# Scatter-add of the experts' rows into the output, one behind the other

### Which function is being tuned?

```python
h = h + merged @ w_out[l]
hn = rmsnorm(h, norm_ffn_g[l]).reshape(B * L, D_MODEL)
...
for g in range(N_EXPERT_GROUPS):
    h1 = jnp.einsum('td,edf->tef', x2, w1[g])
    h3 = jnp.einsum('td,edf->tef', x2, w3[g])
    hh = jax.nn.silu(h1) * h3 * combine[:, g, :, None]
    y = y + jnp.einsum('tef,efd->td', hh, w2[g])
h = h + y_ffn.reshape(B, L, D_MODEL)
```

### What does the change do?

`y_rows`, its zeroing, the second table of destinations, the one-hot adds for experts 30 and 31 and the last reload, adds and stores are gone. SyncE stores `h2` into the output before the first scatter. All 32 experts then scatter with an adding DMA (`compute_op=ALU.add`) straight into the output, with the same row indices as the gather. Two scatters may now meet in a row, and so each waits until the one ahead has landed. All experts take the common path (`round_`), the last two as well.

```diff
-    y_rows = nc.dram_tensor("y_rows", [4 * SEQ, D // 2], F32).ap()
+    sum_rows = out[0].rearrange("t (h d) -> (t h) d", h=2)
...
-            sp.wait_ge(zeroed, 2)
-            for a in range(2 * SEQ // P):
-                sp.dma_start(y_rows[2 * P * a:2 * P * (a + 1), :].rearrange("(p h) d -> p (h d)", h=2),
-                             zero_rows[:, :]).then_inc(st_zero, 16)
...
             load_down(4, 4)
+            for i in range(NT):
+                sp.dma_start(out_rows[i], h2[:, i, :]).then_inc(st_out, 16)
...
             for b in range(ROWS):
-                sp.wait_ge(sca[b], 16 * MOVED)
-            for i in range(NT):
-                for k in range(2):
-                    r0 = 2 * (SEQ * k + P * i)
-                    sp.dma_start(yfin[:, i, k, :],
-                                 y_rows[r0:r0 + 2 * P, :].rearrange("(p h) d -> p (h d)", h=2)).then_inc(ld_y[i][k], 16)
...
-            sp.wait_ge(st_out, 16 * (NT + 1))
+                sp.wait_ge(sca[b], 16 * MOVES[b])
...
-            def scatter(e, col, b, n, scatters=None):
+            def scatter(e, col, b, n, scatters=None, prior=None):
+
                 pool.wait_ge(y_ev, e + 1)
+                if prior is not None:
+                    pool.wait_ge(sca[(b - 1) % ROWS], prior)
                 if scatters is not None:
                     pool.wait_ge(sca[b], scatters)
                 apart(pool)
-                pool.tensor_copy(ixs[b][:, :], idx[:, 1, bass.ds(col, 1)]).then_inc(chain_g, 1)
+                pool.tensor_copy(ixs[b][:, :], idx[:, bass.ds(col, 1)]).then_inc(chain_g, 1)
                 pool.wait_ge(chain_g, n)
                 apart(pool)
                 pool.indirect_dma_start(
-                    out=y_rows, out_offset=bass.IndirectOffsetOnAxis(ap=ixs[b][:, 0:1], axis=0),
-                    in_=ye[b][:, :], in_offset=None,
-                    bounds_check=last_result, oob_is_err=False).then_inc(sca[b], 16)
+                    out=sum_rows, out_offset=bass.IndirectOffsetOnAxis(ap=ixs[b][:, 0:1], axis=0),
+                    in_=ye[b][:, :], in_offset=None, compute_op=ALU.add,
+                    bounds_check=last_row, oob_is_err=False).then_inc(sca[b], 16)
...
             pool.sem_inc(chain_g, ROWS)
+            pool.wait_ge(st_out, 16 * NT)
             round_(0, 0, first=True)
             with pool.Fori(1, ROUNDS - 1) as r:
                 round_(r, r * RING)
             last_round(0, 0)
+            left_rows(0, 0)
...
-            for s in range(LEFT):
-                act.wait_ge(dn_done, ROUNDS * RING + s + 1)
-                act.activation(yl[s][0][:, :], ps[6 + s][:, :], ACT.Copy).then_inc(left_hi, 1)
-                if s < LEFT - 1:
-                    sigmoid(ROUNDS * RING + s + 1, s + 1)
+            round_(ROUNDS, ROUNDS * RING, n=LEFT)
...
-            with dve.If(fullest < CAP + 1):
-                step = Chain(dve, chain_y)
-                for i in range(2):
-                    first_result(i, step)
-                for i in range(NT):
-                    if i in (1, 2):
-                        first_result(i + 1, step)
-                    dve.wait_ge(sum_done, i + 1)
-                    for dh in range(2):
-                        half = h2[:, i, 512 * dh:512 * (dh + 1)]
-                        tt(half, half, ps[SUM_BANKS[i][dh]][:, :], ALU.add).then_inc(yf_ok, 1)
...
+            round_(ROUNDS, ROUNDS * RING, n=LEFT)
             pe.wait_ge(cnt_ok, 1)
             fullest = pe.value_load(cmaxi[0:1, 0:1], min_val=0, max_val=SEQ)
-
-            def down_left(s):
...
-            down_left(0)
-            up_products(1, 1, EXPERTS - 1, 16 * LOADS[1])
-            with pe.If(fullest < CAP + 1):
...
-                for i in range(NT):
-                    pe.wait_ge(ld_y[i][1], 16)
-                    for dh in range(2):
-                        last = mm(ps[SUM_BANKS[i][dh]][:, :], ident, yfin[:, i, 1, 512 * dh:512 * (dh + 1)],
-                                  start=False, stop=True)
-                    last.then_inc(sum_done, 1)
```

More of the change, by code:

```diff
@@ L60 @@
 MOVES = [len(range(b, EXPERTS, ROWS)) for b in range(ROWS)]
-MOVED = ROUNDS * RING // ROWS
-SUM_BANKS = ((0, 1), (2, 4), (6, 3), (5, 7))
 BRANCH_K = (4, 5, 6, 7, 0, 1, 2, 3)
@@ L68 @@
 C_VA = C_I8 + NE
[L69 to L73, removed]
+C_HALF = C_VA + 2 * NT
+C_END = C_HALF + 1
 NB = len(WINDOWS)
@@ L92, in constants @@
             c[:, C_VA + 2 * t + k] = 2 * (P * t + i) + 1
-            c[:, C_VB + 2 * t + k] = 2 * (P * t + i + SEQ * k) + 1
     c[:, C_HALF] = np.where(i < CAP, -1, 0)
-    c[:, C_FOLD:C_TOK] = i[:, None] % (P // 2) == np.arange(NG + EXPERTS)[None, :]
-    c[:, C_TOK:C_END] = 2 * i[None, :] + (i[:, None] >= CAP)
     b = np.zeros((P, 3, NB, P), np.float32)
@@ L152, in program @@
     ones = cst[:, C_ONE:C_ONE + P]
-    fold = cst[:, C_FOLD:C_TOK]
     small = [3.4375]
@@ L254, in program @@
     rank1 = sb("rank1", [P, 2 * NT, P], 43, F32R)
-    row_vals = sb("row_vals", [P, 2 * NT, 2, EXPERTS], 85.5, F32R)
-    rows_kept = sb("rows_kept", [P, 2 * NT, 2, EXPERTS], 60, F32R)
+    row_vals = sb("row_vals", [P, 2 * NT, EXPERTS], 85.5, F32R)
+    rows_kept = sb("rows_kept", [P, 2 * NT, EXPERTS], 60, F32R)
     vals = sb("vals", [P, 2 * NT, 4, EXPERTS], 56, F32R)
@@ L297, in program @@
     cmaxi = held("cmaxi", [P, 1], I32)
-    skip = held("skip", [P, 2, EXPERTS])
-    idx = held("idx", [P, 2, EXPERTS], U32)
+    skip = held("skip", [P, EXPERTS])
+    idx = held("idx", [P, EXPERTS], U32)
     gslot = held("gslot", [P, EXPERTS, 2])
@@ L318, in program @@
     w2s = [sb(f"w2s_{s}", [P, 2, D], at) for s, at in enumerate(w2s_at)]
[L320 to L326, removed]
     ps = [nc.alloc_psum_tensor(f"ps{b}", [P, 512], F32) for b in range(8)]
@@ L345, in program @@
     ld_dn = [sem(f"ld_dn{s}") for s in range(RING)]
-    ld_y = [[sem(f"ld_y{i}_{k}") for k in range(2)] for i in range(NT)]
     ld_half = sem("ld_half")
@@ L395, in program @@
     dn_done, y_ev = sem("dn_done"), sem("y_ev")
[L396 to L399, removed]
     passed = sem("passed")
@@ L490, in _ @@
                 if q == 0:
-                    sp.wait_ge(st_zero, 16 * (2 * SEQ // P))
                     sp.dma_start(land_e[0][:, :, :], wout[:, :, 0:512]).then_inc(ld_e[0], 16)
@@ L560, in _ @@
             for b in range(ROWS):
-                sp.wait_ge(sca[b], 16 * MOVED)
-            for i in range(NT):
-                for k in range(2):
-                    r0 = 2 * (SEQ * k + P * i)
-                    sp.dma_start(yfin[:, i, k, :],
-                                 y_rows[r0:r0 + 2 * P, :].rearrange("(p h) d -> p (h d)", h=2)).then_inc(ld_y[i][k], 16)
-            for i in range(NT - 1):
-                sp.wait_ge(yf_ok, 2 * i + 2)
-                sp.dma_start(out_rows[i], h2[:, i, :]).then_inc(st_out, 16)
-            for dh in range(2):
-                cols = slice(512 * dh, 512 * (dh + 1))
-                sp.wait_ge(yf_ok, 2 * NT - 1 + dh)
-                sp.dma_start(out_rows[NT - 1][:, cols], h2[:, NT - 1, cols]).then_inc(st_out, 16)
-            sp.wait_ge(st_out, 16 * (NT + 1))
+                sp.wait_ge(sca[b], 16 * MOVES[b])
         @block.gpsimd
@@ L588, in _ @@
             pool.tensor_tensor(wf_lo[:, :, :], wf[:, :, :], wf_hi[:, :, :].bitcast(F32), ALU.subtract).then_inc(wf_l, 1)
-            pool.wait_ge(mov_lo, 8)
-            pool.memset(zero_rows[:, :], 0.0).then_inc(zeroed, 1)
             def pair_v(cols):
@@ L607, in _ @@
                 pair_v(bass.ds(p * P, P))
-            last_row, last_result = pool.to_reg(2 * SEQ - 1), pool.to_reg(4 * SEQ - 1)
+            last_row = pool.to_reg(2 * SEQ - 1)
             def gather(col, b, n, gathers=None, turned=None):
@@ L616, in gather @@
                     apart(pool)
-                pool.tensor_copy(ixg[b][:, :], idx[:, 0, bass.ds(col, 1)]).then_inc(chain_g, 1)
+                pool.tensor_copy(ixg[b][:, :], idx[:, bass.ds(col, 1)]).then_inc(chain_g, 1)
                 pool.wait_ge(chain_g, n)
@@ L647, in round_ @@
                         k = k + 1
-                    scatter(e0 + s, r * RING + s, b, k, None if first and m == 0 else moved)
+                    c = (s - 1) % ROWS
+                    prior = blk * (16 * MOVES[c]) + (r * (16 * RING // ROWS) + 16 * ((s - 1) // ROWS + 1))
+                    scatter(e0 + s, r * RING + s, b, k, None if first and m == 0 else moved,
+                            None if first and s == 0 else prior)
             def last_round(e0, blk):
@@ L655, in left_rows @@
                     b, e = s % ROWS, ROUNDS * RING + s
-                    scatter(e0 + e, e, b, e0 * 2 + (EXPERTS + e + 1), blk * (16 * MOVES[b]) + 16 * (e // ROWS))
+                    scatter(e0 + e, e, b, e0 * 2 + (EXPERTS + e + 1), blk * (16 * MOVES[b]) + 16 * (e // ROWS),
+                            blk * (16 * MOVES[(b - 1) % ROWS]) + 16 * ((e - 1) // ROWS + 1))
             pool.wait_ge(tab_ok, 1)
-            pool.wait_ge(zeroed, 3)
```

(105 more changed lines are left out.)

### Where does the old version spend its time?

How to read it: one execution, slowest core, us unless ns; L and a number is a source line. 1 busy time by engine, 2 the same in 40 slices (tenths; PEclk the granted TensorE clock), 3 DMA queues, 4 the chain that set the end, 5 groups by cost and what they waited for, 6 DMA issues and landing times.

```text
span 662.9 us, 9516 instructions
## 1 busy us (share of the span) xinstructions
PE 607.7 (92%) x3442; PEld 415.0 (63%) x3442; DVE 283.1 (43%) x626; ACT 193.9 (29%) x351; POOL 89.1 (13%) x138
## 2 busy tenths in 40 slices
PE   2799999999999999989999978999999988878886
PEld 1785888876767677668888865554555544444442
DVE  3523334267665666667744265232222222222116
ACT  4532432314444434454445231111111101101110
POOL 3100000000000000000000002342334322222200
PEclk9599999999999999989999998998999988888888
DMA  6794550001523254302089985999999999999966
GB/s 237 156 247 145 193 209 0 1 14 52 95 63 96 63 96 145 108 32 95 20 295 412 408 288 185 368 405 406 406 407 407 408 408 407 407 409 406 402 245 247
DMA packets 63598, 155.68 MB, mean 235 GB/s; under 512 B 12868, under 2 KB 25668, under 8 KB 63568
## 3 DMA queue, kind: packets, MB, share of 16 engines
q1 hardware_dynamic: 58032, 144.98, 60.4%
q0 software_dynamic: 4960, 8.23, 3.4%
q10 hardware_dynamic: 576, 2.10, 0.8%
HBM read 147.04 MB, written 16.27 MB: 246 GB/s over the span
## 4 chain that ended last, share of the span: by engine, by line
PE 66%; DMA 17%; SPq 5%; DVE 4%; issue 4%; ACT 3%; POOL 1%; POOLq 0%; DVEq 0%; ACTq 0%
PE ps L1413 40%; DMA w<-in_w 8%; DMA xg<-hn_rows,ixg 7%; PE ps L1751 5%; PE ps L1781 4%; SPq L503 4%; PE ps L1589 3%; PE ps L1517 2%; DMA wf<-in_w_in 2%; PE ps L1533 2%; PE ps L1734 2%; PE ps L1472 1%; SPq L506 1%; PE ps L1644 1%; ACT probs L799 1%
## 5 line engine op out<-in xcount | busy, mean ns | idle before, releaser
L1751 PE MATMUL ps<-w,xT 128*64 128x256 f32 x1024 | 127.0, 399 | 19.6 <-DMA w<-in_w 18.0
L1751 PEld LDWEIGHTS ps<-w,xT 128*64 128x64 f32 x1024 | 77.6, 142 | 75.7 <-issue 36.4
L952 ACT ACTIVATE ye<-ps 128x512 f32<-128x512 f32 x30 | 17.9, 597 | 156.4 <-PE ps L1781 156.4
L1781 PE MATMUL ps<-w2s,hhT 128*64 128x512 f32 x240 | 59.6, 619 | 0.0
L1327 DVE SCALAR_TENSOR_TENSOR hh<-ps,gcol,ex 128x128 f32<-128x128 f32 x32 | 11.2, 351 | 105.7 <-ACT ex L943 105.7
L633 POOL DMA_INDIRECT y_rows<-ye,ixs x30 | 30.8, 1026 | 24.7 <-POOL ixs L630 24.7
L620 POOL DMA_INDIRECT xg<-hn_rows,ixg x29 | 30.3, 1046 | 22.9 <-POOL ixg L617 22.9
L1330 DVE COPY hhT<-ps 128x128 f32<-128x128 f32 x32 | 9.3, 292 | 53.9 <-PE ps L1771 52.8
L1312 DVE TENSOR_TENSOR xT<-ps,gain_x 128x512 f32<-128x512 f32 x32 | 22.1, 692 | 16.4 <-PE ps L1734 16.2
L799 ACT ACTIVATE probs<-sc,nmx 128x144 f32<-128x144 f32 (+3 forms) x32 | 18.1, 568 | 36.0 <-DVE nmx L1104 36.0
L1781 PEld LDWEIGHTS ps<-w2s,hhT 128*64 128x64 f32 x240 | 14.8, 137 | 21.9 <-issue 18.8
(11 more groups left out here) (300 smaller groups left out, 1186.0 us busy)
## 6 DMA issues: line engine op xcount, KB each, us to landing
w<-in_w SPq DMA_DIRECT2D x128, 512.0 KB, 15.5
w2s<-in_w SPq DMA_DIRECT2D x32, 1024.0 KB, 18.0
land_b<-in_w_in SPq DMA_DIRECT2D x4, 2048.0 KB, 19.7
land_s<-in_w_in SPq DMA_DIRECT2D x8, 1024.0 KB, 10.3
y_rows<-zero_rows SPq DMA_DIRECT2D x8, 512.0 KB, 6.7
land_e<-in_w_out SPq DMA_DIRECT2D x2, 2048.0 KB, 8.9
yfin<-y_rows SPq DMA_DIRECT2D x8, 512.0 KB, 7.3
nfb<-nf_rows SPq DMA_DIRECT2D x4, 528.0 KB, 4.2
```

The lines of the kernel that those rows point to most:

```text
L952: act.activation(ye[s % ROWS][:, :], ps[6 + b][:, :], ACT.Copy).then_inc(y_ev, 1)
L1751: last = mm(ps[2 + b][CAP * fh:CAP * (fh + 1), 0:2 * P].rearrange("p (w f) -> p w f", w=2), held, w13[s][:, :, h, k:k + P], start=c == 0 a ...
L1781: last = mm(ps[6 + b][CAP * dh:CAP * (dh + 1), :], hhT[b][:, CAP * j:CAP * (j + 1)], w2s[s][:, j, 512 * dh:512 * (dh + 1)], start=j == 0, ...
```

### How long did it take before?

| | us |
|---|---|
| median of 3 runs (lowest to highest) | 665.65 (665.41 to 667.05) |
| the profiled execution's own time | 664.73 |
| its span | 662.9 |

### What did the forecast say?

The prediction took a serial chain of 32 adding scatters as the bound: from 418.4 us, 31 x 8.4 = 260 plus 7.2 to land makes 686, and about 4 to the end gives 690 us, range 662 to 722.

### What happened to the run time?

The edit cost 3.6% of the run time.

| | before | changed |
|---|---|---|
| median | 665.53 us | 690.19 us |
| lowest to highest | 664.61 to 667.05 | 687.80 to 690.76 |
| span of the profiled execution | 662.9 us | 688.7 us |

The changed kernel is slower: ratio 1.0364, 95% interval 1.0343 to 1.0384.

The account below looks back on a forecast made before the run.

Parts of the forecast that it names:

- What limits the expert stage without the change: Expert stage: engines and gathers, 6 to 7 us per expert to about 530 us; weight stream at 405 GB/s after 540.
- The link is the landing, 0.18 for the index copy, 0.82 of gap and about 0.2 to wake: Between successive scatters: each starts only after the one ahead has landed; 7.2 us per link at today's 6.0 us landing.
- An add makes a landing 1.2 us longer, 7.2 in all, and all 31 links are 8.4 us: Scatter chain: reading and adding destination rows lengthens each landing by 1.2 us, so 31 links of 8.4 make 260 us.
- Every microsecond of landing weighs 32: Whole chain of 32 scatters: each added microsecond of landing counts 32 times in the kernel's time.
- 7.2 us for the last landing and about 4 us to the end of the run: Kernel's end: the last scatter lands 7.2 us after its start, at 686; about 4 us more gives 690.
- The early store of h falls into a free stretch of the DMA engines and costs nothing: Before the first scatter: the store of h meets DMA engines with room, 97 GB/s between 399 and 406 us.
- The removed end saves 6 to 7 us: Kernel's end: leftover products, reload of y, last adds and stores go; about 654 us against 660.22, saving 6 to 7.
- removing the zeroing costs or gives nothing: Zeroing of y_rows and its wait: they cost nothing today, so dropping them changes the time by nothing.
- The way to the other side: Scatter chain: adding scatters land in 6.0 us, 31 links take 223 us, weights set the end, 658 us; faster 0.16.

### Why was the prediction right?

The prediction said 690 us from one chain of 32 scatters; the kernel took 690.19 us. The main cause is the one that it named: each scatter waits for the landing of the one ahead, and an adding scatter lands so late that the link is longer than the 7.4 us an expert needs otherwise. In the changed kernel, with the chain taken away (adding scatters into three separate tensors), the time was 669.2 us; with the add taken away and the chain kept, 658.5 us; with both, 690.2 us. Put on the kernel before (665.3 us), the chain alone cost nothing, the add alone 10 us, and both 31 us. The mechanism was right, but 690.0 against 690.19 us is closer than its terms: several of them missed, and the misses cancel.

- **What limits the expert stage without the change** (7.4 us per expert on average, engines and gathers first, weights after 540 us): right as the price of a turn. A chain with links of 7.3 us, put on the kernel before, left it at 665.3 us, unchanged (ratio 1.0001, interval 0.9980 to 1.0023): that link is hidden. But 7.4 is a mean that lives on a head start. The weights of one expert come in every 8.5 us (78.88 MB between 418 and 632 us, 3.15 MB for an expert), the DMA engines are full over this whole stretch (404 GB/s), and the experts go faster only while they use up the weights in the ring. And with adding scatters but no chain the mean is already 7.7 us, so that is what the chain has to be compared with.
- **The link is the landing, 0.18 for the index copy, 0.82 of gap and about 0.2 to wake**: right where a scatter waits for a landing; the trace shows 1.25 us from a landing to the next scatter's start.
- **An add makes a landing 1.2 us longer, 7.2 in all, and all 31 links are 8.4 us**: the landing was too short, and the mean link came out right by luck. While weights stream a landing takes 7.7 us at the median and a link 8.9; over 23 such links that is some 12 us more than forecast. The first two links took 10.7 and 11.6 us, 5.6 us more. Against that, the last six took 5.5 to 6.4 us, some 15 us less. The whole is 262.5 us for 31 links, 8.47 on average, where 8.4 was forecast.
- **Every microsecond of landing weighs 32**: this step missed. GpSimd waited for a landing ahead of 26 of the 32 scatters. When the loads run out, from about 646 us on, landings take 3.7 to 5.2 us, TensorE needs 6.06 us for each expert that is left, and the last three scatters wait for their product and not for a landing. The chain sets the pace up to about 638 us; what it has done by then is to leave six scatters still to start after the one at 646.3 us; with plain writes only the last was left then.
- **7.2 us for the last landing and about 4 us to the end of the run**: these missed too, in opposite directions. The last scatter landed in 4.4 us, and from there to the end of the run it was 4.7 us (681.4 + 4.4 = 685.8, against 690.5 us for the profiled execution). With 0.5 us more before the first scatter and 2.1 us more for the links, the errors add up to less than 1 us.
- **The early store of h falls into a free stretch of the DMA engines and costs nothing**: this step missed. The engines did have room, but GpSimd waits for that store before it issues anything else, and the gather of expert 3 stood behind it for 11.84 us. The second scatter then waited for its late product, and its own landing took 10.5 us, the longest of all. With the wait moved behind that gather the kernel took 684.6 us in place of 690.2, so the step was worth about 4 to 6 us, of which 3.4 are seen in the first two links.
- **What the add takes from the weight stream**: the prediction had no term for it. Without any chain the adding scatters cost the kernel before 10 us (675.6 against 665.3 us): the queue of the gathers and scatters uses 14.6% of the DMA engines in place of 9.5%, the weights flow 3.4% slower, and TensorE waits more both for weights (22.8 us in place of 18.0) and for gathers (9.5 in place of 3.9). In the changed kernel this cost is hidden behind the chain: SyncE waits 148 us for free slots of the ring there, and TensorE does not wait for weights between 418 and 632 us. Without the chain it shows: adding scatters without a chain take 669.2 us, plain ones 658.5 us even with a chain.
- **The removed end saves 6 to 7 us**: right where it can be seen alone. With the chain on both and plain writes, the old end gives 665.3 us and the new one 658.5 us, 6.8 us less; the delay by the early store is still in the new one. That removing the zeroing costs or gives nothing was not tried by itself.
- **The way to the other side** (if the adding scatter lands in 6.0 us: 658 us): it did not happen, but its price was right. With plain writes, which land in 6.0 us at the median, the kernel took 658.5 us. The last of them landed in 3.4 us, so here too the terms behind the price were not exact.

Why the wait can't just be dropped: the Trainium skill, "DMA: Bandwidth & Descriptors", section "Rules for kernel authors", says of an accumulating DMA that it "reads its destination and writes it later", and that another write landing in between is lost; it asks for a wait on the earlier DMA's semaphore. No run here had two open scatters on one row, so the loss itself is not shown. What the traces show is more packets for the same bytes. The queue of the gathers and scatters over the whole kernel, in packets, MB and share of 16 engines' span, first for the changed kernel, then for the same kernel with plain writes:

```profile
q0 software_dynamic: 7168, 8.42, 5.6%
...
q0 software_dynamic: 5120, 8.41, 3.5%
```

That is 64 more for each of the 32 scatters, and 64 is also the number of half rows that a scatter writes on average (512 tokens, 2 results, 2 halves, over 32 scatters). That these packets are the reads fits, but is not shown.

### What carries over to other kernels?

A serial chain costs nothing as long as its link (landing, plus 1.25 us here from landing to next start) stays below what a turn takes anyway, and once it is above it costs the difference in every turn that it paces: 7.3 us against 7.4 was free, and a mean of 8.5 against the 7.7 of the same adding scatters without the chain cost 21 us. So price the link first, under the traffic that will run beside it, and take the stretches one by one, as its first and last turns differ. Where a stream with a head start feeds the loop, as here, the chain's damage is the work that is left when the stream has ended. And where an engine issues in order, look at everything that stands behind a new wait: here a gather stood behind a store that it had nothing to do with.

### What did the runs show of the hardware beyond what was expected?

- An adding indirect scatter takes GpSimd 1.60 us to issue where a plain one takes 1.03, for the same rows. The index copy that follows took 0.75 us at the median in place of 0.20; it starts while the scatter's issue is still on record (523.38 us, against 522.32 + 1.60).
- It landed in 7.4 to 7.5 us at the median beside the weight stream, where the plain one landed in 6.0 to 6.1; in empty queues the shortest were 3.7 and 2.3 us. The add is worth about 1.4 us either way, and 1.6 to 1.7 us under the chain between 418 and 632 us (7.7 and 7.8 against 6.1).
- The share of busy DMA engines was 1.02 between 540 and 632 us in both kernels, though the one moved 405 GB/s with its weights in demand and the other 385 with SyncE waiting for slots. The share did not tell a stream that limits from one that follows; the waits did.
